# Far keys in 64-row products on the two row halves of the array, decay in V, chunks last to first, dense work at 0.45 per slot

### What is the reference?

```python
h = rmsnorm(x, g_norm) * (1 + scale) + shift
q, k, v, f_logit, z_a, u, z_b, g_a, g_b = split(h @ w_in)
F = cumsum(log_sigmoid(f_logit + b_f))                  # per head, 8 heads of 64
s = einsum('bqhd,bkhd->bhqk', q, k) * 64 ** -0.5 + F[q] - F[k]   # causal
y_a = (softmax(s) @ v) * silu(z_a)
y_b = gelu(s5(u)); y_b = y_b * sigmoid(y_b @ w_glu + b_glu) * silu(z_b)
merged = sigmoid(g_a) * (y_a @ w_up_a) + sigmoid(g_b) * (y_b @ w_up_b)
out = rmsnorm(x + gate * (merged @ w_out), g_final)
```

### What was edited?

Per head and chunk of queries the keys are split. "Far" keys (all chunks before that of the queries) use the 64 rows of the head alone: two key tiles lie on rows 0 to 63 and 64 to 127, and their two products are issued at two positions of the array. F[q] - F[k] is taken apart for them: V and its column of ones are scaled in the front by exp(F at the end of the pair of blocks - F[k]) and stored a second time (V2_d); a bias of the exponential carries the part of the key tile, and a factor `fq` on the output that of the queries. "Near" keys (the chunk's own) are as before, and VectorE adds both parts. Chunks of queries, and dense blocks, go from last to first. The rate of `plan()` is 0.24 for the first 300 slots and 0.45 after. The number of slots stays 1,056. (Moved buffers, the renamed loops over `units` and the matching waits are cut.)

```diff
+        W.act[t + 7].append(("w", ch))
+        if ch < NCH - 1:
+            for o in range(2):
+                W.dve[t + 9 + o].append(("v", ch, o))
+                W.sp[t + 10 + o].append(("v", ch, o))
...
+                elif kind == "v":
+                    _, ch, o = key
+                    sp.wait_ge(s_v2, 2 * ch + o + 1)
+                    kt = 8 * ch + 4 * o
+                    sp.dma_start(out=K.V2_d[:, :, kt:kt + 4, :].rearrange("h p t e -> p h t e"), in_=Vs[o][:]).then_inc(s_v2st[o], 16)
...
+                if s >= 2:
+
+                    pool.memset(Vs[s % 2][:, :, :, 64:65], 1.0).then_inc(s_one, 1)
+                    pool.wait_ge(s_one, s)
...
+                elif kind == "w":
+                    ch = key[1]
+                    act.wait_ge(s_D, ch + 1)
+                    act.activation(out=K.fq[:, ch], in_=wf_[:, :, 2, :], func=AF.Exp).then_inc(s_w, 1)
+                    if ch < NCH - 1:
+                        if ch >= 1:
+                            act.wait_ge(s_v2, 2 * ch)
+                        act.activation(out=wV[:], in_=wf_[:, :, 0:2, :], func=AF.Exp).then_inc(s_w, 1)
...
+                elif kind == "v":
+                    _, ch, o = key
+                    dve.wait_ge(s_w, 2 * ch + 2)
+                    dve.wait_ge(s_vst[o], 16 * (ch + 1))
+                    v_ = Vs[o][:]
+                    dve.tensor_tensor(out=v_, in0=v_, in1=wV[:, :, o, :].unsqueeze(3).to_broadcast([128, 8, 4, 65]), op=ALU.mult).then_inc(s_v2, 1)
...
+                    for o in range(2):
+                        dve.tensor_tensor(out=wf_[:, :, o, :], in0=G[:, :, o, :], in1=E_[:, :, 1:5], op=ALU.subtract)
+                    dve.tensor_tensor(out=wf_[:, :, 2, :], in0=E_[:, :, 0:1].to_broadcast([128, 8, 4]), in1=G[:, :, 1, :],
+                                      op=ALU.subtract).then_inc(s_D, 1)
...
+def attn_units():
+
+    units = []
+    for o in range(NCH):
+        for hp in range(4):
+            if o < NCH - 1:
+                units += [(o, 2 * hp, "far"), (o, 2 * hp + 1, "far")]
+            units += [(o, 2 * hp, "near"), (o, 2 * hp + 1, "near")]
+    return units
...
+        if part == "far":
+
+            for pair in range(4 * g):
+                kt = 8 * (pair // 4) + pair % 4
+                tiles.append((u, [(kt, 0, 4, 0, False)]))
+                tiles.append((u, [(kt + 4, 0, 4, 0, False)]))
...
-        return (0.22 if s < 250 else 0.24) if s <= W.NSLOT else 0.95
+        return (0.24 if s < 300 else 0.45) if s <= W.NSLOT else 0.95
...
+                if part == "far":
+                    for half in range(2):
+                        sp.dma_start(out=Kc[i % NKV][64 * half:64 * half + 64, 0:512],
+                                     in_=K.K_d[h, 0:64, k0 + half * 512:k0 + half * 512 + 512]).then_inc(s_kv[i % NKV], 16)
+                    sp.dma_start(out=Vc[i % NKV][:], in_=K.V2_d[h, :, 8 * c:8 * c + 8, :]).then_inc(s_kv[i % NKV], 16)
+                else:
+                    sp.dma_start(out=Kc[i % NKV][0:KR], in_=K.K_d[h, :, k0:k0 + 1024]).then_inc(s_kv[i % NKV], 16)
+                    sp.dma_start(out=Vc[i % NKV][:], in_=K.V_d[h, :, 8 * c:8 * c + 8, :]).then_inc(s_kv[i % NKV], 16)
...
+                if au[tiles[2 * a][0]][2] == "far":
+                    k_t, q_t, c = arrived(2 * a)
+                    for half in range(2):
+                        rows, k0 = slice(64 * half, 64 * half + 64), tiles[2 * a][1][0][0] % 8 * 128
+                        mm = pe.matmul(S[a % 2][:, half * 512:half * 512 + 512], lhsT=k_t[rows, k0:k0 + 128], rhs=q_t[rows, :],
+                                       start=True, stop=True, tile_position=(64 * half, 0))
+                    mm.then_inc(s_qk, 1)
+                    return
...
+                        i = pair_at(NCH - 1 - o) + (2 * a - first[u]) // 2
+                        act.activation(out=pT[a % 3][:], in_=S[a % 2][:], func=AF.Exp, bias=beta[:, h, i:i + 1]).then_inc(s_exp, 1)
...
+                f_ = far[h % 2]
+                if part == "far":
+                    settled(0)
+                    v.inc(dve.tensor_tensor(out=f_[:], in0=o3, in1=K.fq[:, NCH - 1 - o, h, :].unsqueeze(2).to_broadcast([128, 4, 65]), op=ALU.mult))
+                    return
+                if o < NCH - 1:
+                    settled(0)
+                    v.inc(dve.tensor_tensor(out=f_[:], in0=f_[:], in1=o3, op=ALU.add))
+                    o3 = f_[:]
...
+            for g in range(1, NCH):
+                i = pair_at(g)
+                dve.tensor_tensor(out=beta[:, :, i:i + 4 * g], in0=K.until[:, :, 1:4 * g + 1],
+                                  in1=K.until[:, :, 4 * g:4 * g + 1].to_broadcast([128, 8, 4 * g]), op=ALU.subtract).then_inc(s_beta, 1)
```

More of the change, by code:

```diff
@@ L192, in front_plan @@
         W.dve[sl + 11].append(("c", sl))
+    W.sp[16].append(("nv",))
     for q in range(4):
@@ L247, in front @@
         PS_ = sb("p_pairs", [128, 8, 4])
-        EX = [sb(f"p_until{i}", [128, 8, 5]) for i in range(2)]
+        wf_ = sb("p_wf", [128, 8, 3, 4])
+        wV = sb("p_wV", [128, 8, 2, 4])
         G = sb("p_G", [128, 8, 2, 4])
-        g1 = sb("p_g1", [64, 128])
-        g2 = sb("p_g2", [64, 128])
+        small = sb("s5_small", [128, 256])
+        g1, g2 = small[0:64, 0:128], small[0:64, 128:256]
         R = [sb(f"p_R{i}", [64, 3, 128], BF16) for i in range(2)]
@@ L266, in front @@
         ar, ai, dt_, zr, zi = [sb("s5_" + n, [128, 32]) for n in ("ar", "ai", "dt", "zr", "zi")]
-        th, sh, am1r, am1i, rl2, kr, ki, tq = [sb(f"s5_sm{i}", [128, 32]) for i in range(8)]
+        th, sh, am1r, am1i, rl2, kr, ki, tq = [small[:, 32 * i:32 * i + 32] for i in range(8)]
         smi = sb("s5_smi", [128, 32], I32)
@@ L318, in front @@
         s_cin = K.sem("f_s5_in_c")
+        s_nv = K.sem("f_nvec")
+        s_D = K.sem("p_decay")
+        s_w = K.sem("p_decay_exp")
+        s_v2 = K.sem("p_V_scaled")
+        s_v2st = [K.sem(f"p_V_scaled_st{i}") for i in range(2)]
         s_small = K.sem("f_small")
@@ L449, in sp_prog @@
             sp.dma_start(out=bf_s[:], in_=K.bf_rep.rearrange("p (h t) -> p h t", h=8)).then_inc(s_bf, 16)
-            for dst, src in ((Bn, K.s5_b), (Bs, K.s5_bs), (Dcol, K.s5_d), (tmask, K.tmask), (pid, K.pid), (nv, K.nvec)):
+            for dst, src in ((Bn, K.s5_b), (Bs, K.s5_bs), (Dcol, K.s5_d), (tmask, K.tmask), (pid, K.pid)):
                 sp.dma_start(out=dst[:], in_=src).then_inc(s_s5b, 16)
@@ L1113, with attn_tiles @@
-DVE_OPS = {"h": 2, "T": 1, "t1": 1, "t2": 1, "x": 4, "arg": 4, "yo": 1, "nat": 4, "za": 2, "zb": 3, "ua": 1, "ub": 2, "o": 1, "fin": 5}
+def attn_units():
[6 more added lines that the diff above has]
+    return units
+def attn_tiles(units):
+    tiles = []
+    for u, (o, h, part) in enumerate(units):
+        g = NCH - 1 - o
+        if part == "far":
[4 more added lines that the diff above has]
+        else:
+            P, O = 8 * g, 8 * g + 4
+            tiles.append((u, [(P, 0, 4, 0, False)]))
+            tiles.append((u, [(O, 0, 4, 0, True)]))
+            tiles.append((u, [(P + 1, 1, 3, 0, False), (P + 3, 3, 1, 384, False)]))
+            tiles.append((u, [(O + 1, 1, 3, 0, True), (O + 3, 3, 1, 384, True)]))
+            tiles.append((u, [(P + 2, 2, 2, 0, False), (O + 2, 2, 2, 256, True)]))
+    return tiles
@@ L1116, in plan, with pair_at @@
+def pair_at(g):
+    return 2 * g * (g - 1)
+DVE_OPS = {"far": 1, "h": 2, "T": 1, "t1": 1, "t2": 1, "x": 4, "arg": 4, "yo": 1, "nat": 4, "za": 2, "zb": 3, "ua": 1, "ub": 2, "o": 1, "fin": 5}
 def plan():
     W = Ctx()
-    tiles = attn_tiles()
+    W.au = attn_units()
+    tiles = attn_tiles(W.au)
     W.tiles = tiles
     W.NSLOT = len(tiles) // 2
-    W.first = [next(i for i, t in enumerate(tiles) if t[0] * 8 + t[1] == u) for u in range(64)]
-    W.last = [W.first[u + 1] - 1 if u + 1 < 64 else len(tiles) - 1 for u in range(64)]
+    W.first = [next(i for i, t in enumerate(tiles) if t[0] == u) for u in range(len(W.au))]
+    W.last = [f - 1 for f in W.first[1:]] + [len(tiles) - 1]
+    W.done = [("far" if part == "far" else "h", o, h) for o, h, part in W.au]
@@ L1142, in plan @@
     dve, act = [], []
-    for u in range(64):
-        dve.append((W.last[u] // 2 + 1, 0, ("h", u // 8, u % 8)))
-    turned = [(W.last[8 * g + 7] // 2 + 3, [("T", g, 0), ("T", g, 1)]) for g in range(NCH)]
+    for u, key in enumerate(W.done):
+        dve.append((W.last[u] // 2 + 1, 0, key))
+    turned = [(W.last[W.done.index(("h", g, 7))] // 2 + 3, [("T", g, 0), ("T", g, 1)]) for g in range(NCH)]
     due = {}
@@ L1248, in plan @@
         W.d1[key] = c + 1
-        c += DVE_OPS[key[0]]
+        c += DVE_OPS[key[0]] + (key[0] == "h" and key[1] < NCH - 1)
         W.dn[key] = c
@@ L1261, in stage2 @@
     W = plan()
-    tiles, NSLOT, first, last = W.tiles, W.NSLOT, W.first, W.last
+    au, tiles, NSLOT, first, last = W.au, W.tiles, W.NSLOT, W.first, W.last
     NKV = 4
+    NQ = 3
     with ExitStack() as st:
@@ L1269, in ps @@
```

(101 more changed lines are left out.)

74 lines of the change are left out of this document (37 added, 37 removed).

### What did one profiled run look like?

One profiled execution on the slowest core, in us unless ns is written; L12 is line 12 of the kernel. 1 busy time (PEld: TensorE's weight loads), 2 busy tenths in 40 slices (PEclk: granted clock), 3 DMA queues, 4 the chain that ended last, 5 costly groups with the idle time before them and its releaser, 6 DMA issues.

```text
span 2226.2 us, 50519 instructions; the slowest of 8 cores (2191.9 to 2226.2 us)
## 1 busy us (share of the span) xinstructions
PE 2003.0 (90%) x17458; PEld 1085.9 (49%) x17458; DVE 1051.1 (47%) x1889; ACT 1525.9 (69%) x1977; POOL 370.8 (17%) x455
## 2 busy tenths in 40 slices
PE   6899899888878888898799999989999999999997
PEld 1455444443445555555455555545555544444443
DVE  5477677677645564556421112121012156655564
ACT  2445554566478998989799999999999833332332
POOL 1243334333121221222200000010000011101100
PEclk9899999999989998989899999999999999999998
DMA  9967696455766887876532222262222133303320
GB/s 250 201 170 190 168 274 201 118 178 159 203 170 162 193 179 162 197 198 172 155 100 75 84 76 79 83 176 74 74 77 85 57 114 114 87 28 114 114 76 38
DMA packets 157971, 301.92 MB, mean 136 GB/s; under 512 B 24744, under 2 KB 90696, under 8 KB 154504
## 3 DMA queue, kind: packets, MB, share of 16 engines
q0 software_dynamic: 52512, 156.43, 26.5%
q1 hardware_dynamic: 104352, 140.12, 22.6%
q10 hardware_dynamic: 864, 2.15, 0.4%
HBM read 227.12 MB, written 85.20 MB: 140 GB/s over the span
## 4 chain that ended last, share of the span: by engine, by line
PE 52%; ACT 7%; DMA 6%; issue 4%; DVE 3%; SPq 0%; POOL 0%; DVEq 0%; ACTq 0%; POOLq 0%
PE a_S L1472 20%; PE a_O L1495 9%; PE z_pf L1595 5%; DMA a_V<-V_d 5%; ACT a_pT L1660 5%; PE a_S L1595 4%; PE a_O L1595 2%; PE a_S L1581 2%; PE z_pf L1581 2%; PE a_S L1566 2%; PE z_pf L1566 2%; PE a_O L1581 1%; PE a_O L1566 1%; PE z_pf L1525 1%; DVE z_x L1792 1%
## 5 line engine op out<-in xcount | busy, mean ns | idle before, releaser
L1660 ACT ACTIVATE a_pT<-a_S 128x1024 bf16<-128x1024 f32 x1056 | 1029.2, 1024 | 74.9 <-PE a_S L1472 36.5
L1472 PE MATMUL a_S<-a_Q,a_K 70*128 70x512 bf16 (+3 forms) x2304 | 651.1, 367 | 103.2 <-ACT a_pT L1660 51.7
L1495 PEld LDWEIGHTS a_O<-a_V,a_pT 128*128 128x128 bf16 x8448 | 400.5, 98 | 223.7 <-issue 20.4
L1495 PE MATMUL a_O<-a_V,a_pT 128*128 128x65 bf16 x8448 | 437.8, 195 | 0.4 <-ACT a_pT L1660 0.4
L1472 PEld LDWEIGHTS a_S<-a_Q,a_K 70*128 70x128 bf16 x2304 | 172.9, 97 | 284.9 <-issue 225.4
L1433 POOL DMA_DIRECT2D out<-z_x x28 | 15.0, 536 | 956.2 <-DVE z_x L1792 954.5
L1769 DVE SCALAR_TENSOR_TENSOR z_t<-z_th,z_pf 128x512 f32<-128x512 bf16 x56 | 38.5, 687 | 266.7 <-PE z_pf L1581 262.3
L659 PE MATMUL p_pf<-p_hT,wu 128*128 128x512 bf16 x512 | 128.8, 409 | 26.6 <-DVE p_Q L818 13.9
L482 POOL TENSOR_SCALAR p_hn<-p_x,p_rstd 128x1024 bf16<-128x1024 f32 x32 | 102.9, 3215 | 199.6 <-DVE p_rstd L834 199.2
L633 PE MATMUL p_pf<-wv,p_hT 128*128 128x512 bf16 x512 | 122.3, 382 | 4.7 <-DVE p_V L817 2.4
L659 PE MATMUL p_pf<-p_hT,wk 128*128 128x512 bf16 x512 | 119.7, 386 | 0.0
(11 more groups left out here) (338 smaller groups left out, 3092.7 us busy)
## 6 DMA issues: line engine op xcount, KB each, us to landing
a_K<-K_d SPq DMA_DIRECT2D x288, 140.0 KB
a_V<-V_d SPq DMA_DIRECT2D x288, 130.0 KB
p_x<-x POOLq DMA_DIRECT2D x56, 512.0 KB, 7.0
z_x<-x POOLq DMA_DIRECT2D x32, 512.0 KB, 11.6
out<-z_x POOLq DMA_DIRECT2D x32, 512.0 KB, 3.8
M_d<-s_M SPq DMA_DIRECT2D x32, 320.0 KB, 4.4
z_mg<-M_d POOLq DMA_DIRECT2D x32, 320.0 KB, 4.3
V_d<-p_V POOLq DMA_DIRECT2D x16, 520.0 KB, 8.5
```

What stands on the lines that cost most here:

```text
L1472: mm = pe.matmul(S[a % 2][:, c0:c0 + nq * 128], lhsT=k_t[:, k0:k0 + 128], rhs=q_t[:, i0 * 128:(i0 + nq) * 128], start=(j == 0), stop=(not ...
L1495: mm = pe.matmul(o3[:, i0 + t, :], lhsT=pT[a % 3][:, c0:c0 + 128], rhs=v_t[:, kt - 8 * c, :], start=new, stop=ends)
L1660: act.activation(out=pT[a % 3][:], in_=S[a % 2][:], func=AF.Exp).then_inc(s_exp, 1)
```

### What were the times without the change?

| what | value |
|---|---|
| time, median of 2 runs | 2259.02 us (2217.46 to 2300.58) |
| profiled execution, its own time | 2227.39 us |
| its span, slowest core | 2226.2 us |
| spans of all cores | 2191.9 to 2226.2 us, granted clock 0.969 to 0.978 |
| busy share PE / DVE / ACT / POOL | 90% / 47% / 69% / 17% |
| DMA | 301.92 MB, mean 136 GB/s |

### What was expected?

The prediction took ScalarE to set the late slots and TensorE alone the dense tail. From 2227 it took 160 off the tail, added 60 for slots, subtracted 10 for early slots and added 10 for the front: 2118 us, range 2065 to 2190.

### Faster or slower?

New time over old: 1.0383, so slower.

The kernel became slower: 2307.84 us, median of 11 runs, against 2216.12 us before (10 runs). The ratio is 1.0383, with a 95% interval of 1.0355 to 1.0412, some 85 us of 2216. In some executions the cores of one die were granted a lower clock (0.80 for 0.95) and the kernel took up to 7% longer; the ratios leave these executions out, the medians do not. The profiled execution took 2302.78 us, its slowest core 2301.7 us.

What follows compares the result with a forecast made beforehand.

Steps and rivals of the forecast that it cites:

- The tail loses 155 to 165 us: Dense rest after the last slot: with more dense work placed in the slots, it shortens by 155 to 165 us.
- TensorE needs 0.95 us in a far slot, 0.25 for the pair, 0.25 for P.V, 0.45 dense: Far slots: score time about halves if the row halves run side by side, leaving TensorE 0.95 us; near slots need 1.15.
- The slot grows by 0.06 to 0.08 us for ScalarE's dense activations, 60 us with the near slots; the early slots give 10 back: Slots: about twice the dense activations per slot cost 50 us over 700 slots, near slots add 10; early slots return perhaps 10.
- the engine that was said to set the slot: Slots from about 1100 us on, before the change: ScalarE sets their 1.02 us, with 98 exponentials in 100 us.
- The front grows by 10 us: Front: 14 scalings of V on VectorE and 14 more stores add 10 us, an estimate.
- some of it in front of V's next use: Front: part of the scaling and storing of V comes before V's next use, within the 10 us estimate.
- The strongest other way: the halves run one after the other, 2230 us: Far slots: 1.15 us of TensorE, 140 us over 700 slots, front 20 longer; about 2230, no gain; no separate chance given.
- The sum: Whole kernel: 2227 - 160 + 60 - 10 + 10, given as about 2120, with 2118 us predicted.

### Why was the prediction wrong?

The forecast was 2118 us, 2065 to 2190; the kernel takes 2307.84 us against 2216.12 before, 3.8% slower. The main cause of the loss is three costs that the change brought with it, and that the forecast put at nothing or at a quarter: loads that wait for a Q buffer (68 us), a far exponential made slower by its bias column (41 us), and a front held up by the second use of V's buffers (39 us), each measured by taking it out alone. With all three out the kernel takes 0.9840 of the time before, 120 us less: a small gain in place of the loss.

That the gain is then 1.6% and not 4.4% has a second cause: far slots did not become cheaper for TensorE. Two far products side by side on the row halves save 0.21 us, and the two changes a slot between full array and row halves cost 0.2 us. A late far slot needs 1.11 us of TensorE with the halves, and 1.11 with plain products of 70 rows.

The steps of the forecast, one by one:

- *The tail loses 155 to 165 us.* Nearly right: 455 to 306 us, 149 less.
- *TensorE needs 0.95 us in a far slot, 0.25 for the pair, 0.25 for P.V, 0.45 dense.* Wrong: it needs 1.11. The two products do run together: the pair spans 0.39 us, and with both on one half 0.60, and the slots grew by 116 us from slot 350 on (by about 193 in all, part of it at a lower clock). But P.V begins 0.32 us after the pair and not 0.22, and the pair 0.53 after two dense products, where near scores, which use the full array, begin 0.43 to 0.44 after such two in the same trace. The weights of the first product after a change are loaded only when it starts, and not 0.21 us ahead as between products of the full array. With plain 70-row products, the three side costs taken out in both kernels, the slots were 1247 us against 1222 with the halves, and the whole kernel 0.9896 against 0.9840 of the time before. The Trainium skill, "TensorEngine Tiling (Array Packing)", Key Properties, states that changing the tiling mode, not only the tile, drains TensorE; the traces agree, with 0.1 us for each change. At 0.2 us for both changes and 0.21 saved, one pair for each visit to the halves gains next to nothing; that several pairs in a row would gain more is not shown. What the changes cost in kernel time was not measured alone: no run kept the halves and left the changes out.
- *The slot grows by 0.06 to 0.08 us for ScalarE's dense activations, 60 us with the near slots; the early slots give 10 back.* Wrong: the slots grew by 182 us. With the dense work dealt out at 0.24 to the end they were still 99 us longer than before, so more than half of the growth is not the dense work's. One part is the bias column, which the forecast did not price at all. The far exponential takes 1117 ns instead of 1024; without the column the kernel is 41 us faster. The price could be read before: in the kernel before, the tanh that reads a bias column (`z_bgl`) and the one that does not differ by the same amount:

```profile
L1652 ACT ACTIVATE z_th<-z_pf x56: 591/592/616, 1190.8 to 2186.3; 128x512 bf16<-128x512 f32 x56
...
L1650 ACT ACTIVATE z_th<-z_pf,z_bgl x14: 682/687/692, 1141.1 to 2077.0; 128x512 bf16<-128x512 f32 x14
```

  At 95 ns and 896 far exponentials that is 85 us of the engine that was said to set the slot. The Trainium skill, "ScalarE: Activation LUTs", What ACT_TABLE_LOAD costs, states about 93 ns for each per-partition pointer operand; the traces agree, with 93 ns on the exponential.
- *Loads.* The forecast had no term for them, and this is the largest single miss. The new order of units puts two near units, five slots or less than 6 us together, ahead of each far pair, and with three Q buffers the next far unit's Q is issued only then; from that issue to the landing of V it takes 7.3 us. TensorE stood up to 5.4 us at such a border (39.8 us in 22 waits of the late slots) and ran on at 1.2 GHz for some us. A fourth buffer made the kernel 68 us faster, 2228.6 us.
- *The front grows by 10 us.* It grew by 49, 10 of which may be the spread of runs. The 14 scalings are 2.3 us each, 32 us of VectorE; they work in V's own two buffers, and evictions of the next V waited 85.6 us for the stores out of these. Without scaling and store the kernel was 39 us faster. The forecast named "some of it in front of V's next use", and gave it a quarter of its size.
- *The strongest other way: the halves run one after the other, 2230 us.* The slot it gave, 1.15 us of TensorE, was nearly the one measured, 1.11, but for another reason; the halves run side by side.
- *The sum.* Its terms, 2227 - 160 + 60 - 10 + 10, make 2127 us and not 2118. It changes nothing in the outcome.

With Q buffers, bias column and V's scaling out together, some 63 us are left to the forecast, 4.4% under 2216. 39 of them are in the slots, 1222 us against the 1183 or so that the forecast had; the rest is in front and tail, 10 each. In the late slots TensorE is then busy 95% of the time, in the fullest 100 us 99.97, and ScalarE 91%. The 39 us are put down to the changes of mode, by the gaps in the trace; that share is argued, not measured. By these shares ScalarE would be next, had the far slot become cheaper.

### What carries over to other kernels?

Before packing two small products side by side, count the changes between array modes in the loop: here one pair of 512 columns a slot saved 0.21 us and going there and back cost 0.2. Price a bias column from any activation in the same trace that has one, and when short units are put between long ones, count buffers in time (slots times their length, here 5 slots or less than 6 us) against issue plus landing of the next unit's loads (7.3 us). A second use of a staging buffer, such as scaling in place and storing again, is priced by how long it holds the buffer, not by the engine's busy time.

### What did the runs show of the hardware?

- Two 64-row products of 512 columns on the two row halves span 0.39 us together, each of them 0.37 to 0.39, two in sequence on one half 0.60 (full clock).
- Each change between full array and row halves costs about 0.1 us at the full clock (0.32 for 0.22 us behind a pair, 0.53 for 0.43 ahead of it); in these stretches the weights for the first product after it load when it starts, not 0.21 us ahead.
- A bias column adds 93 ns to an exponential of 128 x 1024 and 95 ns to a tanh of 128 x 512.
- After a wait of 3.5 us TensorE ran at 1.2 GHz from 1448.8 to about 1454 us (a pair on the halves spans 0.61 for 0.39 us), before the granted clock rose again.
